# Position DFT folded by even and odd symmetry, with the modulation products of layer 1 issued in another stage

### Which function is being tuned?

```python
mod_l = (silu_c @ w_mod[i] + b_mod[i]).reshape(b, N_MOD, 1, d)   # per layer i: 2048 x 12288
h_l = modulate(x, g_pre_mix[i], mod_l[:, 0], mod_l[:, 1])
q_l, k_l, v_l, f_l = split_proj(h_l @ w_in[i])
attn_l = latent_attention(q_l, k_l, v_l, k_c, v_c)
four_l = fourier_mix(f_l, w_four[i])
mix_l = merge_groups(attn_l, four_l, g_attn_out[i], g_four_out[i], w_out[i])
...
def fourier_mix(u, w_four):
    b, t = u.shape[:2]
    g = u.reshape(b, t, N_FOURIER_GROUPS, FOURIER_GROUP).astype(jnp.float32)
    f = jnp.fft.fft2(g, axes=(1, 3), norm='ortho').real.astype(u.dtype)
    return jnp.einsum('btgc,gcd->btgd', f, w_four).reshape(b, t, FOURIER_WIDTH)

def conv_glu(h, w_up, conv_w, conv_b, w_down):
    u = h @ w_up
    gate, val = u[..., :FFN_DIM], u[..., FFN_DIM:]
    return (jax.nn.gelu(dwconv3(gate, conv_w, conv_b)) * val) @ w_down
```

### What does the change do?

- The position DFT uses that a cosine is even and a sine odd about position 1024. Stage A sums each latent position t with its mirror 2048 - t (the channel product of `fT` plus that of a reversed copy `fR`), so that 8 blocks remain, and one block holds position 1024. Stage F makes the cosine part and the sine part in two banks; their sum is output position k, their difference output position 2048 - k. Two passes of 9 + 8 matmuls per group take the place of four passes of 32. The edge columns take 9 small matmuls per group in the first pass.
- The group map `w4` is multiplied into the channel DFT matrix at the start of stage A's Fourier blocks (`fold_tables`); its matmul in stage F is gone.
- All 48 modulation items of layer 1 are issued in stage U of layer 0, one at the end of each of the 44 feed-forward blocks, two at every eighth, with three tiles. PSUM banks 4 to 6 instead of 4 to 7 serve the value half there.
- To fit, some tiles of stage A are single or share space (`t1`, `t2`, `gst`, `wv`, `vst`).

```diff
-            for l in range(1, nlayers):
-                for it_ in range(48):
-                    self.todo.append(("item", l, it_))
-                self.todo.append(("fn", lambda l=l: (self.evac_A(l), self.evac_B(l))))
+        def plan_layer(self, l):
+            for it_ in range(48):
+                self.todo.append(("item", l, it_))
+            self.todo.append(("fn", lambda l=l: (self.evac_A(l), self.evac_B(l))))
...
-        keep = 41 if nlayers > 1 else 0
+        keep = 0
...
-        DMA("pq", wv_t[:, :, :], wv[l], [], ["wv"])
+        DMA("pq", wv_t[:, :, :], wv[l], [], ["wv"] + ([("xb", 1)] if l == 0 else []))
+        DMA("pq", w4_t[:, :, :], w4[l], [], ["w4"])
...
+        def f_fold(g, q):
+            b2 = g % 2
+            pb = g_bank()
+            for jj in range(2):
+                i0 = (2 * q + jj) * 128
+                o_ = ps[pb][:, jj * 256:(jj + 1) * 256]
+                MM(o_, fT[b2][:, i0:i0 + 128], csw[:, g, :], True, False, [("fT", b2), "csw"], [P(pb)])
+                MM(o_, fR[b2][:, i0:i0 + 128], csn[:, g, :], False, True, [("fR", b2), "csn"], [P(pb)])
+            CP(gst[b2][:, q * 512:(q + 1) * 512], ps[pb][:, :], [P(pb)], [("gst", 0)])
...
+                    if 1024 <= t0 < T:
+                        CP(fR[g % 2][:, T - t0 - n + 1:T - t0 + 1], ps[pa][:, n - 1::-1], [P(pa)], [("fR", g % 2)])
...
+        DMA("sp", tabC[:, :, :], dftc_d[:, :, :], [], ["tabC"])
+        DMA("sp", tabS[:, :, :], dfts_d[:, :, :], [], ["tabS"])
         for g in range(8):
-            DMA("sp", gcs[:, g, :, :], GCS[:, g, :, :], [("GCS", g)], [("gcs", g)])
+            DMA("sp", gcs[:, g, 0:gw_], GCS[:, g, 0:gw_], [("GCS", g)], [("gcs", g)])
...
+        def norm(pb, n, fo_, ftok, yi, outs, off):
+            rstd(ps[pb][:, :n], n, 1.0 / 1024, [P(pb)], off=off)
+            for g in range(8):
+                STT(yst[yi][:, g, :n], fo_[:, g, :n], gy_t[l][:, 8 + g:9 + g], rs_t[:, off:off + n], ALU.mult, ALU.mult,
+                    [ftok, ("gy", l), ("rs", off)], [("yst", yi)], relax=True)
...
+        for kc in range(2):
+            k0 = kc * 512
...
+            for g in range(8):
+                pA, pB = 2 * (g % 2), 2 * (g % 2) + 1
+                for i in range(9):
+                    lt = gsl(g, i, 0) if i < 8 else gcs[:, g, GE:GX]
+                    MM(ps[pA][:, :], lt, tabC[:, i, k0:k0 + 512], i == 0, i == 8, [("gcs", g), "tabC"], [P(pA)])
+                for i in range(8):
+                    MM(ps[pB][:, :], gsl(g, i, 1), tabS[:, i, k0:k0 + 512], i == 0, i == 7, [("gcs", g), "tabS"], [P(pB)])
...
+                pipeF.tick()
+                CP(flo[:, g, :], ps[pB][:, :], [P(pB)], [tlo])
...
+                    TT(fhi[:, g, :], ps[pA][:, 511::-1], flo[:, g, 511::-1], ALU.subtract, [P(pA), tlo], [thi])
+                TT(flo[:, g, :], ps[pA][:, :], flo[:, g, :], ALU.add, [P(pA), tlo, thi], [tlo])
+                for (fx, tx, j) in ((flo, tlo, 0), (fhi, thi, 1)):
+                    si = 2 * (g % 2) + j
+                    ACT(sqf[si][:, :], fx[:, g, :], AF.Square, [tx], [("sqf", si)])
+                    pipeF.defer(1, lambda g=g, j=j, si=si: stat(g, 5 + j, sqf[si], 512, ("sqf", si)))
...
-                if l == 0:
-                    modbg.step(1)
...
     def phase_U(l, src):
...
+        bg = l + 1 < nlayers
+        if bg:
+            modbg.setup([AR.alloc([128, 16, 256], BF16, "wmU") for _ in range(3)])
+            modbg.plan_layer(l + 1)
...
-                pb = 4 + it % 4
+                pb = 4 + it % 3
...
             DMA("sp", ACTD[:, fc, :NT], as_[:, :NT], [at], [("ACTD", fc)])
+            if bg:
+                modbg.step(2 if fc % 8 == 7 else 1)
+        if bg:
+            modbg.flush()
         S.barrier()
```

More of the change, by code:

```diff
@@ L25 @@
 NSLOT = 8
+GE = 16 * 128
+GX = 17 * 128
+GW = GX + 512
+FTW = T + 8 + CTX
 NEXTMOD = True
@@ L256, in build_nc @@
     ropes_d = din("ropes", [128, T])
-    dftc_d = din("dftc", [128, 16, T], BF16)
-    dfts_d = din("dfts", [128, 16, T], BF16)
+    dftc_d = din("dftc", [128, 9, 1026], BF16)
+    dfts_d = din("dfts", [128, 8, 1024], BF16)
     dftcc_d = din("dftcc", [128, 2, CTX], BF16)
@@ L266, in build_nc @@
     VD = dscr("VD", [128, 18, 256], BF16)
-    GCS = dscr("GCS", [128, 8, 18, 256], BF16)
+    GCS = dscr("GCS", [128, 8, GW], BF16)
     YT = dscr("YT", [128, 16, TA], BF16)
@@ L477, in phase_A @@
         hT = AR.alloc([128, 16, TA], BF16, "hT")
-        xb = [AR.alloc([128, 16, 256], F32, "xb") for _ in range(2)]
-        sq = [AR.alloc([128, 16, 256], BF16, "sq")]
         if l == 0:
+            AR_xb = (AR.off + 63) // 64 * 64
+            xb = [AR.alloc([128, 16, 256], F32, "xb") for _ in range(2)]
+            sq = [AR.alloc([128, 16, 256], BF16, "sq")]
             wm_t = [AR.alloc([128, 16, 256], BF16, "wm") for _ in range(2)]
@@ L484, in phase_A @@
         wb = [AR.alloc([128, 16, 128], BF16, "wqkf") for _ in range(3)]
-        wv_t = AR.alloc([128, 16, 256], BF16, "wv")
         sqh = [AR.alloc([128, 512], BF16, "sqh") for _ in range(2)]
         qn = [AR.alloc([128, 512], BF16, "qn") for _ in range(2)]
-        t1 = [AR.alloc([128, 512], F32, "t1") for _ in range(2)]
-        t2 = [AR.alloc([128, 512], F32, "t2") for _ in range(2)]
+        t1 = [AR.alloc([128, 512], F32, "t1")] * 2
+        t2 = [AR.alloc([128, 512], F32, "t2")] * 2
         qo = [AR.alloc([128, 512], BF16, "qo") for _ in range(2)]
-        fT = [AR.alloc([128, 512], BF16, "fT") for _ in range(2)]
-        gst = [AR.alloc([128, 4, 256], BF16, "gst") for _ in range(2)]
-        vst = AR.alloc([128, 18, 256], BF16, "vst")
+        fT = [AR.alloc([128, FTW], BF16, "fT") for _ in range(2)]
+        fR = [AR.alloc([128, 1032], BF16, "fR") for _ in range(2)]
+        gst = [AR.alloc([128, GW], BF16, "gst")] * 2
+        w4_t = AR.alloc([128, 8, 128], BF16, "w4")
+        csw = AR.alloc([128, 8, 256], BF16, "csw")
+        csn = AR.alloc([128, 8, 256], BF16, "csn")
+        if l == 0:
+            wv_t = nc.alloc_sbuf_tensor_at("wv0", [128, 16, 256], BF16, offset=AR_xb + 16384)
+        else:
+            wv_t = AR.alloc([128, 16, 256], BF16, "wv")
+        if l == 0:
+            vst = nc.alloc_sbuf_tensor_at("vst0", [128, 18, 256], BF16, offset=AR_xb)
+        else:
+            vst = AR.alloc([128, 18, 256], BF16, "vst")
+        print("A slack", AR.hi - AR.off)
         DMA("sp", ropec[:, :], ropec_d[:, :], [], ["ropec"])
@@ L511, in phase_A @@
         it = 0
-        DMA("pq", wv_t[:, :, :], wv[l], [], ["wv"])
+        DMA("pq", wv_t[:, :, :], wv[l], [], ["wv"] + ([("xb", 1)] if l == 0 else []))
+        DMA("pq", w4_t[:, :, :], w4[l], [], ["w4"])
+        for b2 in range(2):
+            S.op("dve", lambda e, b2=b2: e.memset(fR[b2][:, 0:8], 0.0), [], [("fR", b2)])
         pipe = Pipe()
@@ L534, in qk_stage3 @@
             MM(ps[pc][:, :n], swp_t[:, :], qn[b2][:, :n], True, True, [("qn", b2), "swp"], [P(pc)])
-            TT(t1[b2][:, :n], qn[b2][:, :n], ropec[:, t0:t0 + n], ALU.mult, [("qn", b2), "ropec"], [("t1", b2)])
-            TT(t2[b2][:, :n], ps[pc][:, :n], ropes[:, t0:t0 + n], ALU.mult, [P(pc), "ropes"], [("t2", b2)])
-            TT(qo[b2][:, :n], t1[b2][:, :n], t2[b2][:, :n], ALU.add, [("t1", b2), ("t2", b2)], [("qo", b2)])
+            TT(t1[b2][:, :n], qn[b2][:, :n], ropec[:, t0:t0 + n], ALU.mult, [("qn", b2), "ropec"], [("t1", 0)])
@@ L538, in qk_stage3, with fold_tables @@
+            TT(t2[b2][:, :n], ps[pc][:, :n], ropes[:, t0:t0 + n], ALU.mult, [P(pc), "ropes"], [("t2", 0)])
+            TT(qo[b2][:, :n], t1[b2][:, :n], t2[b2][:, :n], ALU.add, [("t1", 0), ("t2", 0)], [("qo", b2)])
             DMA("sp", QK[:, cb, t0:t0 + n], qo[b2][:, :n], [("qo", b2)], [("QK", cb)])
[L540 to L551, removed]
+        def fold_tables():
+            for half in range(2):
+                for part in range(2):
+                    pb = 3 + 2 * half + part
+                    MM(ps[pb][:, :], cs_t[:, part * 128:(part + 1) * 128], w4_t[:, half * 4:half * 4 + 4, :], True, True,
+                       ["cs", "w4"], [P(pb)])
+                    src_ = ps[pb][:, :].rearrange("p (g d) -> p g d", g=4)
+                    CP(csw[:, half * 4:half * 4 + 4, part * 128:(part + 1) * 128], src_, [P(pb)], ["csw"])
+                    ACT(csn[:, half * 4:half * 4 + 4, part * 128:(part + 1) * 128], src_, AF.Identity, [P(pb)], ["csn"],
+                        scale=(-1.0 if part else 1.0))
@@ new lines, in phase_A, with g_bank @@
+        gcount = [0]
+        def g_bank():
+            gcount[0] += 1
+            return 3 + gcount[0] % 4
+        def f_fold(g, q):
[7 more added lines that the diff above has]
+            CP(gst[b2][:, q * 512:(q + 1) * 512], ps[pb][:, :], [P(pb)], [("gst", 0)])
@@ new lines, in f_rest @@
+        def f_rest(g):
+            b2 = g % 2
+            pb = g_bank()
+            MM(ps[pb][:, 0:128], fT[b2][:, 1024:1152], csw[:, g, 0:128], True, True, [("fT", b2), "csw"], [P(pb)])
```

(115 more changed lines are left out.)

### Where does the old version spend its time?

How to read it: one execution, slowest core, us unless ns; L and a number is a source line. 1 busy time by engine, 2 the same in 40 slices (tenths; PEclk the granted TensorE clock), 3 DMA queues, 4 the chain that set the end, 5 groups by cost and what they waited for, 6 DMA issues and landing times.

```text
span 8305.2 us, 99553 instructions; the slowest of 8 cores (8248.1 to 8305.2 us)
## 1 busy us (share of the span) xinstructions
PE 6738.8 (81%) x39156; PEld 3662.3 (44%) x39156; DVE 1960.5 (24%) x2297; ACT 2539.5 (31%) x4392; POOL 305.4 (4%) x373
## 2 busy tenths in 40 slices
PE   1369678968599999978878397899578999997887
PEld 1235333346355455445445144333553444444556
DVE  0233001114233333311010350011232333330110
ACT  2422117745322222211322331377352222221111
POOL 0000000001100000000000000000110000000000
PEclk8689889979899999989789698999899999998998
DMA  9862781044422222256565433100543222226766
GB/s 174 159 112 79 187 164 40 11 104 153 130 56 53 52 56 53 51 135 151 113 150 108 127 80 131 70 11 6 145 139 94 61 54 61 54 56 149 182 126 154
DMA packets 422570, 829.18 MB, mean 100 GB/s; under 512 B 52576, under 2 KB 327648, under 8 KB 382688
## 3 DMA queue, kind: packets, MB, share of 16 engines
q0 software_dynamic: 50688, 369.65, 25.5%
q1 hardware_dynamic: 371424, 453.17, 16.1%
HBM read 995.51 MB, written 196.87 MB: 144 GB/s over the span
## 4 chain that ended last, share of the span: by engine, by line
PE 69%; DMA 14%; ACT 6%; DVE 5%; issue 2%; POOL 2%; SPq 1%; DVEq 0%; ACTq 0%; POOLq 0%
PE psb L282 69%; DVE xbo L296 2%; DMA wm<-wmod 2%; DMA ab<-ACTD 2%; DMA wdn<-wdn 2%; ACT hst L285 2%; DMA wmF<-wmod 2%; POOL sqm L759 1%; DMA wo<-wout 1%; SPq L305 1%; ACT hstd L285 1%; DVE mixs L296 1%; DMA HT<-hstd 1%; DMA wqkf<-wqkf 1%; ACT rs L285 1%
## 5 line engine op out<-in xcount | busy, mean ns | idle before, releaser
L282 PE MATMUL psb<-hTu,wup 128*128 128x512 bf16 (+1 forms) x12672 | 2588.4, 367 | 85.0 <-DMA hTu<-HT 85.0
L282 PEld LDWEIGHTS psb<-hTu,wup 128*128 128x128 bf16 x12672 | 1240.4, 98 | 1433.0 <-issue 90.4
L282 PE MATMUL psb<-ab,wdn 128*128 128x384 bf16 (+1 forms) x8448 | 1412.2, 330 | 223.5 <-DMA ab<-ACTD 193.0
L282 PEld LDWEIGHTS psb<-ab,wdn 128*128 128x128 bf16 x8448 | 851.6, 101 | 758.0 <-issue 289.9
L285 ACT ACTIVATE pT<-psb 128x512 bf16<-128x512 f32 (+1 forms) x1168 | 625.7, 592 | 200.4 <-PE psb L282 200.1
L282 PE MATMUL psb<-hT,wqkf 128*128 128x512 bf16 (+1 forms) x2624 | 580.0, 376 | 130.8 <-DMA wqkf<-wqkf 78.8
L285 ACT ACTIVATE gbuf<-psb 128x512 f32<-128x512 f32 (+1 forms) x396 | 225.4, 569 | 1498.1 <-PE psb L282 1494.1
L282 PE MATMUL psb<-yb,wo 128*128 128x256 bf16 x4352 | 527.0, 277 | 133.7 <-DMA yb<-YT 79.7
L299 DVE CAST vbuf<-psb 128x512 bf16<-128x512 f32 (+1 forms) x396 | 261.4, 660 | 1497.0 <-PE psb L282 1496.9
L282 PE MATMUL psb<-tab,gcs 128*128 128x512 bf16 x2048 | 460.7, 384 | 126.8 <-DMA tab<-dfts 126.8
L282 PEld LDWEIGHTS psb<-yb,wo 128*128 128x128 bf16 x4352 | 431.9, 99 | 195.5 <-issue 139.4
(11 more groups left out here) (86 smaller groups left out, 3809.6 us busy)
## 6 DMA issues: line engine op xcount, KB each, us to landing
wdn<-wdn POOLq DMA_DIRECT2D x96, 1408.0 KB, 11.2
wup<-wup POOLq DMA_DIRECT2D x88, 1024.0 KB, 8.5
wm<-wmod POOLq DMA_DIRECT2D x56, 1024.0 KB, 12.3
ab<-ACTD SPq DMA_DIRECT2D x20, 2112.0 KB, 26.8
wmF<-wmod POOLq DMA_DIRECT2D x40, 1024.0 KB, 10.6
R<-xbo SPq DMA_DIRECT2D x17, 2048.0 KB, 7.2
xall<-R SPq DMA_DIRECT2D x5, 6144.0 KB, 34.1
ACTD<-ast SPq DMA_DIRECT2D x44, 576.0 KB, 2.7
```

Of the source, the lines that this page charges most:

```text
L282: return S.op("pe", lambda e: e.matmul(out, lhsT, rhs, start=start, stop=stop), r, w)
```

### How long did it take before?

| what | value |
|---|---|
| time, median of 2 runs | 8324.3 us (8303.17 to 8345.43) |
| profiled execution | 8306.72 us |
| its span, slowest core | 8305.2 us (cores 8248.1 to 8305.2) |
| TensorE matmul busy | 6738.8 us, 81% |
| VectorE, ScalarE, GpSimd busy | 1960.5, 2539.5, 305.4 us |
| chain that ended last, by engine | TensorE 69%, DMA 14%, ScalarE 6%, VectorE 5% |
| chain, DMA of modulation weights | 2% in stage A, 2% in stage F |

### What did the forecast say?

The prediction took TensorE to bound the position DFT and, from the fourth block of stage U on, to wait for two loads in a row. Sum: 8324 - 460 - 55 + 38 + 630, about 8475; predicted 8470 us, range 8290 to 8590.

### What happened to the run time?

New time over old: 1.0246, so slower.

In comparable runs the changed kernel takes 8510.5 us (median; 8498.63 to 8523.71). The ratio to the kernel before is 1.0246 with a 95% interval of 1.0221 to 1.0272, so it is slower by 2.5%. The changed kernel's times go up to 9498.46 us, and those of before to 9029.0 us, because in some runs the four cores of one die, or of both, ran at a lower clock; these runs are left out here and in the experiments, so that the last two of those rest on one execution each. The profiled execution of the changed kernel took 8510.52 us, its span is 8509.0 us (before: 8305.2).

A forecast was written before the change was run, and what follows sets the result against it.

The forecast's parts named there:

- The gaps: Stage U of layer 0: TensorE waits for two 1 MB loads in a row, 630 us in all.
- The strongest way to end elsewhere: Stage U of layer 0: the two loads overlap, each gap only 9 us, about 8235 us; no separate chance given.
- The position DFT: Stage F, both layers: TensorE bounds it; about 128 us, 142 in layer 0, removing some 460 us.
- the first tables: Stage F: 19 us added to the matmul time for loading the first tables.
- the stall between the passes: Stage F: 10 us of stall while VectorE does 16 norms of 0.75 us between the passes.
- Stage A of layer 0: Stage A of layer 0: eight modulation loads go, which gives back about 55 us.
- the 6.7: Stage A of layer 0: us saved per modulation load removed, from chunks with a load against 3.7 us without one.
- The 239 us: Stage A of layer 0: time the chain needs for 23 chunks with a load, basis of the 55 us given back.
- The products in stage U: Stage U of layer 0: 48 modulation items cost about 0.8 us of TensorE each, 38 us.

The follow-up runs named there:

- the move alone: The kernel before with only the modulation items of layer 1 moved to stage U of layer 0, position DFT and group map unchanged: a span of 8871.1 us.

### Why was the prediction right in sign and size, and which terms were off?

The main cause of the measured outcome: in stage U of layer 0 (the up-projection) the next block's weights were no longer loaded a block ahead, because their issue came to stand in GpSimd's queue behind a modulation load that waits for products at the very end of the current block. TensorE waited 40 times for them, 598.2 us in all, and its matmuls took 66.9 us more, mostly at a lower clock behind the waits. With the step moved from the end of the block to its front and nothing else changed, that stage's run of matmuls fell from 2077.6 to 1411.4 us and the kernel from a span of 8509.0 to one of 7833.6, against 8305.2 before the change. The fold of the position DFT was a gain all along: with the modulation items moved and the DFT as it was, the span was 8871.1 us, 362.1 more than with both.

The prediction was 8470 us in a range of 8290 to 8590; comparable runs took 8510.5 us. Its sum made the kernel slower by nearly 2%, it came out slower by 2.5%, and "slower by over 2%" had been given 0.45, as much as "within 2%". Point by point:

- **The gaps** (predicted: 40 of 15 us and 6 more at the five double steps, 630 us). Measured: 598.2 us over 40 gaps, 14.2 at a single step and 20.2 at a double one. The mechanism, the count and the 6 us held; the 15 was 0.8 too long. That it came so near is partly luck: it was taken from a load of half the size that stood behind a modulation tile in stage A before the change and took 13.51 us, while a load of the full size behind such a tile here took about 13.
- **The strongest way to end elsewhere** (the two loads overlap and each gap is 9 us, about 8235 us) did not happen. With the weights issued as late but ahead of the modulation load, the gaps were 9.5 us each and the span was 8285.1 us. That is about what it would have looked like.
- **The position DFT** (predicted: TensorE bounds it; 128 us per layer, 142 with the context, some 460 saved). Measured: 126.0 us in layer 1 and 133.4 in layer 0, 473 saved. Its parts were near too: 20.7 us for the first tables in layer 0 (19 predicted), and for the stall between the passes (10 predicted) a wait of 5.8 us while VectorE does the norms and one of 3.2 just ahead of them, for the sums of squares. What the prediction did not say is that some 90 of the saved us are not the DFT's: with the modulation items moved and the DFT as it was, stage F of layer 0, the position DFT's stage, already fell from 423.4 to 332.9 us.
- **Stage A of layer 0**, which holds the input projections and the channel DFT (predicted: eight loads less give back 55 us). Measured: 32. Two steps were off. With the modulation items moved and the DFT as it was, it was 45.6, so each load was worth 5.7 us and not the 6.7 taken. The 239 us behind the 6.7 fit the chain of the kernel before from 312.25 to 551.53 us, and the first 23.95 us of that are the wait for the stage's first weights, which stays (23.56 us with the move alone); without them the same working gives 45. Then the fold's work in stage A was taken to be free, and with the fold the stage ends 13.6 us later than with the move alone. About 6 of these lie where the fold works: 2.8 where its tables are made (113.5 us for 110.7) and 3.5 in the blocks of the channel DFT (144.5 for 141.0). The other 7 come up earlier, where the loads set the pace, and their cause stays open; the end of stage A differs by more than that among the eight cores of one run (775.5 to 793.1 us).
- **The products in stage U** (predicted: 38 us). Measured: 44.3 us of busy time, and with the step at the front the run of matmuls was 40.7 us longer than before the change.
- **The slower matmuls behind a wait** were not a term of the sum at all, and they are the largest miss, 66.9 us. In the first 3 us after a wait of about 14 us the granted clock was 0.53 of full speed, the lower of its two levels within the reading, and 1.00 in the rest of the block; without the waits it was 1.00 all through. The Trainium skill, on the page "TensorE: Matmul & The Clock Gate" (section "What's actually happening"), says that "the default state is throttled, and activity releases the throttle". The trace agrees, with 0.53 behind a wait and 1.00 later.

Added up, the predicted sum was 153 us more than before and the measured one 204. Of the 51 between them the slower matmuls make 67 and stage A 23; the gaps, shorter than taken, give back 32, the DFT 13, and the products cost 6 more. So the sum came nearer than its terms: 96 us of misses one way stand against 45 the other. The time itself came nearer still, 40 us off, because the sum started from 8324 us, a median of two runs, while the profiled execution before took 8306.72.

### What carries over to other kernels?

A load issued in order waits for whatever the load ahead of it waits for: when background loads are added to a queue, look at what each of them waits for, and at whether the next load that the main loop needs stands behind it. Put the background step where its wait is over early, here right behind the issue of the main loop's next load instead of at the end of the block; that one move was worth 675 us of 8509 here. The Trainium skill's page "DMA: Bandwidth & Descriptors" (section "Rules for kernel authors") has the general form, to issue the load early and wait for it late; the run with the step at the front agrees, with no wait left for these weights.

### What did the runs show of the hardware that was not expected?

A wait costs TensorE more than its length, and a shorter wait no less: behind 40 waits of 15.0 us on the average the wide matmuls took 66.9 us longer, 1.7 us each, and behind 40 waits of 9.5 us at least 71.1 us longer, 1.8 each. In the first 3 us behind a wait the granted clock was 0.53 of full speed and, with the shorter waits, 0.50 (from 2396.9 us).

Two 1 MB loads in one queue overlap in part. Issued first, the up-projection weights land in 8.4 us (median) and make gaps of 9.5 us; issued 0.5 us behind one other load of the same size, they land in about 13 us and make gaps of 14.2. The load in front thus adds 4.7 us, and not a whole 8.4.

A wait can be put down to an engine that has nothing to do with it: in the run with the weights issued first, 31 of 40 gaps were named after ScalarE's GELU, which only ended at about the time when the load landed. With the step at the front the next block's matmuls began 9 us before that GELU ended.
